# Moving small copies, one convolution tap and three of four recurrence products from VectorE to GpSimd in a two-layer hybrid trunk

**Profiler page.** How to read it: one execution, slowest core, us unless ns; L and a number is a source line. 1 busy time by engine, 2 the same in 40 slices (tenths; PEclk the granted TensorE clock), 3 DMA queues, 4 the chain that set the end, 5 groups by cost and what they waited for, 6 DMA issues and landing times.

```text
span 1366.2 us, 18825 instructions; the slowest of 8 cores (1360.7 to 1366.2 us)
## 1 busy us (share of the span) xinstructions
PE 1307.5 (96%) x6448; PEld 602.7 (44%) x6448; DVE 596.8 (44%) x841; ACT 502.1 (37%) x759; POOL 226.0 (17%) x500
## 2 busy tenths in 40 slices
PE   3887999999999999999999999999999999999997
PEld 1333444444444444444444444444444444444443
DVE  3787645666664344423364335423354222221122
ACT  3667774576763332221143233221143201111110
POOL 3213212011022121011022113011022102000000
PEclk9998999999999999999999999999999999999999
DMA  9999997777488539844568429944468439962022
GB/s 209 191 168 206 208 184 176 139 123 124 85 227 181 148 92 185 140 77 78 101 184 185 138 88 169 156 72 84 85 176 182 129 108 170 170 103 50 30 94 93
DMA packets 52077, 188.09 MB, mean 138 GB/s; under 512 B 6032, under 2 KB 6160, under 8 KB 51728
## 3 DMA queue, kind: packets, MB, share of 16 engines
q0 software_dynamic: 29520, 106.57, 47.9%
q1 hardware_dynamic: 22320, 80.26, 17.8%
q10 hardware_dynamic: 144, 0.05, 0.0%
HBM read 259.87 MB, written 33.55 MB: 215 GB/s over the span
## 4 chain that ended last, share of the span: by engine, by line
PE 88%; DMA 5%; DVE 3%; issue 2%; POOL 1%; ACT 1%; DVEq 0%; SPq 0%; ACTq 0%; POOLq 0%
PE psum L868 43%; PE psum L933 22%; PE psum L877 11%; PE psum L921 7%; PE psum L901 2%; DMA wring<-w_sc 2%; PE psum L943 2%; DMA WORK<-x 1%; DMA wring<-w_dn 1%; DMA GAIN<-gains 1%; DVE WORK L1108 0%; DVE A L1194 0%; PE psum L911 0%; DVE psum L1103 0%; POOL STAT L1271 0%
## 5 line engine op out<-in xcount | busy, mean ns | idle before, releaser
L868 PE MATMUL psum<-XN,wring 128*128 128x512 bf16 x2816 | 634.2, 379 | 4.5 <-DVE A L1124 3.5
L868 PEld LDWEIGHTS psum<-XN,wring 128*128 128x128 bf16 x2816 | 273.6, 98 | 329.8 <-issue 6.8
L933 PE MATMUL psum<-wring,A 128*128 128x512 bf16 x1408 | 307.5, 379 | 0.6 <-DMA wring<-w_dn 0.6
L1124 DVE TENSOR_TENSOR A<-A,psum 128x512 bf16<-128x512 bf16 x176 | 120.3, 685 | 292.9 <-PE psum L868 282.4
L877 PE MATMUL psum<-XN,wring 128*128 128x512 bf16 x896 | 218.2, 393 | 15.0 <-DVE Y L1198 6.8
L983 ACT ACTIVATE A<-psum 128x512 bf16<-128x512 f32 x176 | 105.0, 597 | 315.9 <-PE psum L868 315.5
L933 PEld LDWEIGHTS psum<-wring,A 128*128 128x128 bf16 x1408 | 136.9, 98 | 163.0 <-issue 1.1
L1103 DVE TENSOR_TENSOR psum<-psum,GAIN 128x1024 f32<-128x1024 f32 x64 | 78.9, 1232 | 283.2 <-ACT WORKB L964 283.2
L964 ACT ACTIVATE WORKB<-psum 128x1024 bf16<-128x1024 f32 x64 | 65.5, 1024 | 341.9 <-PE psum L933 254.9
L877 PEld LDWEIGHTS psum<-XN,wring 128*128 128x128 bf16 x896 | 88.0, 101 | 127.7 <-issue 33.3
L921 PE MATMUL psum<-wring,Y 128*128 128x512 bf16 x512 | 116.1, 380 | 3.3 <-DVE Y L1172 3.3
(11 more groups left out here) (116 smaller groups left out, 604.4 us busy)
## 6 DMA issues: line engine op xcount, KB each, us to landing
wring<-w_gu POOLq DMA_DIRECT2D x96, 512.0 KB, 16.6
hbuf<-WORK SPq DMA_DIRECT2D x48, 512.0 KB, 4.1
WORK<-hbuf SPq DMA_DIRECT2D x48, 512.0 KB, 4.7
wring<-w_dn POOLq DMA_DIRECT2D x44, 512.0 KB, 6.5
WORK<-x SPq DMA_DIRECT2D x32, 512.0 KB, 10.5
wring<-w_outs POOLq DMA_DIRECT2D x20, 512.0 KB, 7.1
wring<-w_sc POOLq DMA_DIRECT2D x12, 768.0 KB, 27.6
out<-WORK SPq DMA_DIRECT2D x16, 512.0 KB, 2.9
```

The lines of the kernel that those rows point to most:

```text
L868: ins = e.matmul(ps(s.bank), lhsT=W[:, c, s.up * P:(s.up + 1) * P], rhs=XN[s.half][:, c, toks(s.tile)], start=(c == 0), stop=(c == KC - 1))
L933: ins = e.matmul(ps(it.pair + q), lhsT=A[it.b // 4][:, c, blk(it.b % 4)], rhs=W[:, c % 2, q * NT:(q + 1) * NT], start=(c == 0), stop=(c == ...
L1124: e.tensor_tensor(out=a, in0=a, in1=ps(s.bank), op=ALU.mult).then_inc(sems["up"], 1)
```

**Timings so far.**

- time, median of 3: 1368.29 us
- the profiled execution's own time, and its span: 1367.81 us, 1366.2 us
- busy share PE / DVE / ACT / POOL: 96% / 44% / 37% / 17%
- PE busy in tenths, 40 slices: 3887999999999999999999999999999999999997
- DVE busy in tenths, 40 slices: 3787645666664344423364335423354222221122
- POOL busy in tenths, 40 slices: 3213212011022121011022113011022102000000
- DMA busy in tenths, 40 slices: 9999997777488539844568429944468439962022
- L964 Square behind a projection, 128x1024, mean: 1024 ns
- L1103 gain product, 128x1024, mean: 1232 ns
- L1108 scale and residual add, 128x1024, mean: 1284 ns

**Reference program.**

```python
def even_mixer(h, ...):                       # layer 0
    z = h @ w_in
    xa, ga, bg, cg, hs = split(z, 5 x 512 columns)
    xa = causal_dwconv(xa, conv_w) + conv_b   # 4 taps
    ya = rg_lru(xa, ...) * gelu(ga)           # scan h_t = a_t h_(t-1) + b_t
    yb = bg * causal_dwconv(cg * hs, sc_conv_w)   # 3 taps
    return concatenate([ya, yb]) @ w_out

def reference(x, ...):                        # x: (8, 2048, 1024) float32
    h = x
    for layer in range(2):                    # layer 1 has odd_mixer (pooling, spatial gate)
        m = mixer(rms_norm(h, pre_mix))
        h = h + rms_norm(m, post_mix)
        f = (silu(n @ w_gate) * (n @ w_up)) @ w_down    # n = rms_norm(h, pre_ffn), hidden 2816
        h = h + rms_norm(f, post_ffn)
    return h
```

**Patch.** On GpSimd, in place of VectorE: the copies into and out of the carries of both convolutions and of the scan, the first tap of the short convolution, and the product with the gelu for channel groups 0, 1 and 2 (group 3 stays). The post-mixer and pre-FFN norm weights of layer 0 are loaded in turn 2 of the mixer, and the first behind a count of TensorE, instead of in turn 1. The last output block of the run is computed one half of its columns after the other, with its square, gain product, residual add and store by halves. Several numbers of the order are changed.

```diff
 NWS = 40
+GAINS_AFTER = 2
 EARLY = 17
-KEPT = 9
+KEPT = 10
 SETUP_PARTS = 3
-LOADS_AFTER = (2, 5, 6, 7)
-WRI_AFTER = 5
+LOADS_AFTER = (2, 4, 7, 7)
+WRI_AFTER = 3
...
-OUT_SLOTS = 9
+OUT_SLOTS = 11
 NORM_LAG = 3
 MIX_FROM = 0
 MIX_TO = 44
-NORM_EVERY = (1, 0, 0, 1, 1, 0)
-ALONE_LINE = "xa0 cv0 | ri1 ix1 th1 | cg0 | bg0 | hs0 ex1 pp0 sc0 bx1 sq1 | ga1 ge1 yl1"
+NORM_EVERY = (1, 1, 1, 1, 1, 0)
+ALONE_LINE = "xa0 | ri1 th1 ix1 cv0 | cg0 | hs0 pp0 | bg0 bx1 ex1 sc0 sq1 | ga1 ge1 yl1"
...
-            if i == 1:
-                self.set_gain(POST_MIX, 0)
+            if i == GAINS_AFTER:
+                self.set_gain(POST_MIX, 0, ("pe", self.n["pe"]))
...
+        self.add("gain", slot=slot, l=l, after=behind or self.gain_xn[slot])
...
+        s["y"] = "ylru" if s.j == 3 else "yg"
+        self.count(s, **{s.y: 1})
+        self.give_up(((s.y, s[s.y]), ("carh", s.carh)), s.XC, s.R)
...
-                    for c in range(HC):
+                    order = itertools.product(range(2), range(HC)) if it.halved else ((q, c) for c in range(HC) for q in range(2))
+                    for q, c in order:
                         unit_landed(s.units[c // 2])
                         W = unit_view(s.units[c // 2], D)
-                        for q in range(2):
-                            ins = e.matmul(ps(it.pair + q), lhsT=A[it.b // 4][:, c, blk(it.b % 4)], rhs=W[:, c % 2, q * NT:(q + 1) * NT],
-                                           start=(c == 0), stop=(c == HC - 1))
-                            if c == HC - 1:
-                                ins.then_inc(sems["pe"], 1)
+                        ins = e.matmul(ps(it.pair + q), lhsT=A[it.b // 4][:, c, blk(it.b % 4)], rhs=W[:, c % 2, q * NT:(q + 1) * NT],
+                                       start=(c == 0), stop=(c == HC - 1))
+                        if c == HC - 1:
+                            ins.then_inc(sems["pe"], 1)
...
+                elif k == "post2" and s.it.halved:
+                    it = s.it
+                    dve.wait_ge(f"c_gain{it.post}", loaded_gains[it.post])
+                    cols = [slice(q * NT, (q + 1) * NT) for q in range(2)]
+                    for q in range(2):
+                        dve.wait_ge("ssq", it.sq1 - 1 + q)
+                        e.tensor_tensor(out=ps(it.pair + q), in0=ps(it.pair + q), in1=GAIN[:, it.post, cols[q]],
+                                        op=ALU.mult).then_inc(sems["mn"], 1)
+                    dve.wait_ge("mn", it.mv)
+                    dve.wait_ge("rstd", it.rs1)
+                    dve.wait_ge(it.loaded[0], it.loaded[1])
+                    for q in range(2):
+                        e.scalar_tensor_tensor(out=hst(it.slot)[:, cols[q]], in0=ps(it.pair + q), scalar=STAT[:, it.st1, 2:3],
+                                               in1=hst(it.slot)[:, cols[q]], op0=ALU.mult,
+                                               op1=ALU.add).then_inc(sems["hres"], 1)
...
-                elif k == "lru_xa":
-                    s = s.s
-                    XA = tmp(s.XA)
-                    own()
-                    dve.wait_ge("carx", s.carx - 1)
-                    dve.wait_through(s.XAf)
-                    step_done(e.tensor_copy(out=XA[:, 0:3], in_=CARX[:, s.j, 0:3]))
-                    own()
-                    dve.wait_ge("xa", s.xa)
-                    e.tensor_copy(out=CARX[:, s.j, 0:3], in_=XA[:, NT:NT + 3]).then_inc(sems["carx"], 1)
...
+                    dve.wait_ge("vself", 4)
                     dve.wait_ge("carh", s.carh - 1)
                     e.tensor_tensor_scan(out=HS[:, 0:NT], data0=tmp(s.XA)[:, 0:NT], data1=I, initial=CARH[:, s.j:s.j + 1],
                                          op0=ALU.mult, op1=ALU.add).then_inc(sems["hs"], 1)
-                    dve.wait_ge("hs", s.hs)
-                    e.tensor_copy(out=CARH[:, s.j:s.j + 1], in_=HS[:, NT - 1:NT]).then_inc(sems["carh"], 1)
-                elif k == "lru_y":
+                elif k == "lru_y" and s.s.y == "ylru":
                     s = s.s
                     dve.wait_ge("hs", s.hs)
                     dve.wait_ge("ge", s.ge)
@@ -1174,23 +1191,18 @@
                 elif k == "sc_pp":
                     s = s.s
                     PP, CV = tmp(s.PP), tmp(s.CG)
-                    own()
-                    dve.wait_ge("carp", s.carp - 1)
                     dve.wait_through(s.PPf)
-                    step_done(e.tensor_copy(out=PP[:, 0:2], in_=CARP[:, s.j, 0:2]))
                     dve.wait_ge("cg", s.cg)
                     dve.wait_ge("pe", s.phs)
                     e.tensor_tensor(out=PP[:, 2:2 + NT], in0=CV[:, 0:NT], in1=ps(s.bhs), op=ALU.mult).then_inc(sems["pp"], 1)
-                    own()
-                    dve.wait_ge("pp", s.pp)
-                    e.tensor_copy(out=CARP[:, s.j, 0:2], in_=PP[:, NT:NT + 2]).then_inc(sems["carp"], 1)
                 elif k == "sc":
                     s = s.s
                     PP, CV = tmp(s.PP), tmp(s.CG)
-                    e.tensor_scalar(out=CV[:, 0:NT], in0=PP[:, 0:NT], scalar1=vc(VC_SCW + s.j), scalar2=None,
-                                    op0=ALU.mult).then_inc(sems["scv"], 1)
+                    dve.wait_ge("carp", s.carp)
+                    dve.wait_ge("sct", s.sct)
                     for t in range(1, 3):
-                        dve.wait_ge("scv", s.scv - 3 + t)
+                        if t > 1:
+                            dve.wait_ge("scv", s.scv - 1)
                         e.scalar_tensor_tensor(out=CV[:, 0:NT], in0=PP[:, t:t + NT], scalar=vc(VC_SCW + 4 * t + s.j),
                                                in1=CV[:, 0:NT], op0=ALU.mult, op1=ALU.add).then_inc(sems["scv"], 1)
                     dve.wait_ge("scv", s.scv)
@@ -1296,6 +1308,54 @@
                 elif k == "constants":
                     e.dma_start(out=SGW[:], in_=sgwT[:]).then_inc(sems["c_sgw"], 16)
                     e.dma_start(out=POOLW[:], in_=pool_w[:]).then_inc(sems["c_poolw"], 16)
+                elif k == "lru_xa":
+                    s = s.s
+                    XA = tmp(s.XA)
+                    pool.wait_ge("vself", 4)
+                    pool.wait_ge("carx", s.carx - 1)
+                    pool.wait_through(s.XAf)
+                    e.tensor_copy(out=XA[:, 0:3], in_=CARX[:, s.j, 0:3]).then_inc(sems["xh"], 1)
+                    pool.wait_ge("xa", s.xa)
+                    pool.wait_ge("xh", s.xh)
+                    e.tensor_copy(out=CARX[:, s.j, 0:3], in_=XA[:, NT:NT + 3]).then_inc(sems["carx"], 1)
+                elif k == "lru_scan":
+                    s = s.s
+                    pool.wait_ge("hs", s.hs)
+                    e.tensor_copy(out=CARH[:, s.j:s.j + 1], in_=tmp(s.R)[:, NT - 1:NT]).then_inc(sems["carh"], 1)
+                elif k == "lru_y" and s.s.y == "yg":
+                    s = s.s
+                    pool.wait_ge("hs", s.hs)
+                    pool.wait_ge("ge", s.ge)
+                    e.tensor_tensor(out=Y[:, s.j, toks(s.t)], in0=tmp(s.R)[:, 0:NT], in1=tmp(s.XC)[:, 0:NT],
+                                    op=ALU.mult).then_inc(sems["yg"], 1)
+                elif k == "sc_pp":
+                    s = s.s
+                    PP, CV = tmp(s.PP), tmp(s.CG)
+                    pool.wait_ge("vself", 4)
+                    pool.wait_ge("carp", s.carp - 1)
+                    pool.wait_through(s.PPf)
+                    e.tensor_copy(out=PP[:, 0:2], in_=CARP[:, s.j, 0:2]).then_inc(sems["ph"], 1)
+                    pool.wait_ge("pp", s.pp)
+                    pool.wait_ge("ph", s.ph)
+                    e.tensor_copy(out=CARP[:, s.j, 0:2], in_=PP[:, NT:NT + 2]).then_inc(sems["carp"], 1)
+                elif k == "sc_tap":
+                    s = s.s
+                    pool.wait_ge("c_vec", 16)
+                    e.tensor_scalar(out=tmp(s.CG)[:, 0:NT], in0=tmp(s.PP)[:, 0:NT], scalar1=vc(VC_SCW + s.j), scalar2=None,
+                                    op0=ALU.mult).then_inc(sems["sct"], 1)
...
+                elif s.kind == "hstore" and s.it.halved:
+                    it = s.it
+                    for q in range(2):
+                        sp.wait_ge("hres", it.hv + q)
+                        e.dma_start(out=rows(out, it)[:, q * NT:(q + 1) * NT],
+                                    in_=hst(it.slot)[:, q * NT:(q + 1) * NT]).then_inc(sems[f"st{it.slot}"], 16)
...
```

More of the change, by code:

```diff
@@ L71 @@
                "ypool")
-DVE_SIGNALS = ("setup", "vself", "mask", "mn", "hres", "xn", "up", "carx", "cv", "xcb", "ix", "bx", "hs", "carh", "ylru", "pp", "carp",
+DVE_SIGNALS = ("setup", "vself", "mask", "mn", "hres", "xn", "up", "cv", "xcb", "ix", "bx", "hs", "ylru", "pp",
                "scv", "ysc", "carq", "lev", "pb", "vn", "t1", "yu")
-POOL_SIGNALS = ("ident", "ms", "rstd")
+POOL_SIGNALS = ("ident", "ms", "rstd", "xh", "carx", "ph", "carp", "sct", "carh", "yg")
 class Step(dict):
@@ L391, in beside_outputs, with set_gain @@
         return both
-    def set_gain(self, slot, l):
```

(58 more changed lines are left out.)

1 line of the change is left out of this document (added).

**Estimate beforehand.** VectorE's in-order chain was taken to bound the first half's mixer, with TensorE setting the pace overall; 1368.3 - 5.4 (mixer) - 1.1 (tail) = 1361.8 us, with 1351 to 1369 us in 8 cases of 10.

**Effect.** Run time stayed within half a per cent, up by 0.33%.

The changed kernel took 1371.53 us (median of 20 runs), the kernel before, on the same chip, 1368.03 us: a ratio of 1.0033 [1.0018, 1.0049]. The medians differ by 3.5 us, to the slower side; 1361.8 us was predicted. The profiled execution took 1371.62 us with a span of 1370.1 us. (Now and then an execution of either kernel is disturbed and takes some 2 to 18% longer; the ratios leave those out.)

What follows compares the result with a forecast made beforehand.

Steps and rivals of the forecast that it cites:

- Where the kernel was bound: First half's mixer alone, 40 to 140 us: 19.3 of TensorE's 19.7 us idle end on a VectorE result.
- The relief of VectorE by 10.8 us: First half's mixer: copies (5.1 us), first tap (2.9) and products (2.8) leave VectorE, some 10.8 of 80.9 us.
- Half of it comes back, 5.4 us: First half's mixer: slower GpSimd versions, added hand-overs and full DMA queues leave 5.4 of the 10.8 us as gain.
- The second half's mixer gains nothing, since TensorE has no gap there: Second half's mixer, beside the feed-forward: no gain, because TensorE has no gap there.
- the reordered line counts at zero: Order of the steps: the reordered line, like the later gain loads, was counted at zero.
- The tail, 1.1 us: Last block: halving the Square (1.0 us) and gain product (1.2 us) shortens the chain behind the last matmul by 1.1 us.
- The rival, weight loads held up in GpSimd's program order, 1374 us: GpSimd's waits delay weight loads, TensorE waits for weights, 6 us lost, 1374 us; slower by over 0.2% had chance 0.11.

**Why the prediction was wrong.**

The prediction said 1361.8 us, faster by 6.5 us; the kernel became slower, 1371.5 us against 1368.0. **The main cause is the work given to GpSimd beyond the first half's small copies.** With the order, the halved tail and the first half's carry copies as changed, but the first tap, the products and the second half's copies back on VectorE, the kernel took 1365.6 us where the changed kernel took 1371.1 and the kernel before 1368.5 on the same chip (ratios 0.9974 [0.9963, 0.9984] and 1.0022 [1.0011, 1.0033]); it is called the better kernel below. In the profiles 3.7 us of this were there when the first mixer ended, and up to there only the tap and the products differ.

- **Where the kernel was bound: right.** In the first half's mixer TensorE waited for VectorE's in-order chain. Every large wait of that stage still ended on VectorE after the change.
- **The relief of VectorE by 10.8 us (5.1 for copies, 4.9 by the rows of all five kinds, 2.9 for the first tap, 2.8 for products): half of it.** Between 40 and 140 us VectorE's busy time fell by 5.7 us, from 80.9 to 75.2. The prediction subtracted what left and took the rest as unchanged. But the second and third tap grew from 751 to 1070 ns on average and the scan from 1286 to 1499, 5.7 us together. They are long exactly where they run together with GpSimd: in the profile of the changed kernel, over the eight cores, 233 of these taps ran clear of a GpSimd product, with a mean of 740 ns, and 23 ran beside one for over 0.1 us, with a mean of 1947; 100 scans ran clear of the GpSimd tap at 1284 ns, 28 beside it took 1583. With only the copies on GpSimd no tap was above 755 ns and no scan above 1286. The Trainium skill, "SBUF — State Buffer", section "Who interferes with whom", says that a VectorE instruction with two SBUF inputs contends with a GpSimd instruction that reads SBUF, since its second input comes through a read interface that the two engines share. The trace agrees that they contend (1947 against 740 ns), though not in whom it delays (last section).
- **"Half of it comes back, 5.4 us": this step failed.** To the end of the first mixer (445 matmuls' worth of TensorE work) the changed kernel took 154.7 us against 154.3: nothing came back, and in the better kernel it was 150.2. TensorE's idle time shows both sides: behind the first 60 us it fell by 1.9 us, so some relief arrived, and in the first 60 us it rose by 2.7. The step had no term for what GpSimd does with the moved work, only the word "slower". A tap that VectorE does in 0.48 us takes 1.57 to 1.63 on GpSimd and lies in the same chain, between the product ahead of the convolution and its second tap; from that product to the convolution's result one piece took 6.97 us, and 5.62 with the tap back inside VectorE's chain. And what stands behind a moved operation in GpSimd's program waits with it: between 40 and 140 us GpSimd idled 31.1 us in front of one kind of two-column copy, and in the opening the root of a norm, whose sum was ready at 36.6 us, was computed at 40.1, with VectorE and then TensorE waiting for it. With everything on VectorE TensorE's idle time in the first 60 us was 25.7 us, as before the change (25.6); in the changed kernel it was 28.3, and 28.1 with the opening's order numbers put back. The small copies alone already show most of that: with nothing else moved it was 27.0 on the chip of that 25.7, and 27.8 in the better kernel.
- **"The second half's mixer gains nothing, since TensorE has no gap there": true for a gain, but the stretches up to its output projection lost 2.6 us.** A stage in which TensorE never waits can still be made to wait. 1.5 us are one wait near 390 us: a one-column copy of the scan's last column, now on GpSimd, holds a down-projection weight load until the scan is done, 2.4 us later than without; the load falls together with the reload of x, which takes 5.9 us instead of 4.2, and the residual add and the output projection wait for x. The wait took 1.5 to 2.0 us in the mean over the cores whenever the second half's copies were on GpSimd, alone or with the rest, and 0.03 us or less in the three kernels that had the new order and these copies on VectorE. Another 0.9 us came with the new order in every kernel that had it, with everything on VectorE as well, and 0.7 us or more were won in the long rest of the run in all of these; so "the reordered line counts at zero" was nearly right in sum. Which of the order's numbers does either was not separated.
- **The tail, 1.1 us: 0.66, and by another path.** From the last matmul to the end it fell from 9.69 to 9.03 us. The prediction took the chain of Square, gain product, residual add and store for the one that ends the run. That chain did get shorter, by 1.4 us to the landing of the last store, but the end hangs on GpSimd's closing drain instruction, 7.45 us in every profile, and so on its last root: that root came 0.66 us sooner, through the half Square (0.69 for 1.12 us with the reading of its sum) and its earlier start. The half gain product is off that path.
- **The rival, weight loads held up in GpSimd's program order, 1374 us: the nearer story.** Its price was too high and its victim partly another: besides one weight load it was the roots of the norms that stood behind the moved work, and TensorE met the late weight load as a late x, not as a late weight.

What stays open is how much of the loss in the first mixer comes through TensorE's clock, and whether the moved work costs as much everywhere. Of the 3.7 us between the changed and the better kernel at the end of the first mixer, TensorE was idle for only 1.1; for 2.6 it was busy longer with the same matmuls, at the 1.2 GHz level for 24.6 us instead of 16.2. In the last 94 matmuls' worth of that mixer, 32.8 us long, the changed kernel's granted clock was at that level for 9.1 to 13.7 us, with TensorE idle for 7.9 us, and that of the kernel before for 5.7 to 8.0, with 5.9 us idle (three profiles each). In that stretch VectorE also waited 2.4 to 6.3 us, by core, for a reload of x, issued at 104 to 110 us and landed at 120 to 127; in the better kernel these waits were 1.4 to 5.7 us. What makes the clock fall was not separated from the moved work.

On another, quicker chip no loss appeared. The kernel with everything moved in the first half took as long to the end of the first mixer there as the one with nothing moved (150.3 and 150.5 us), and copies alone 149.2. The kernel with all the moved work and the opening's old order numbers took 1366.0 us there, 1.0000 [0.9989, 1.0010] of the kernel before, and 150.9 to the end of the first mixer. The changed kernel was not run on that chip, and this one not on the chips that show the loss; so it stays open whether the moved work costs 5.5 us only together with the opening's new order, or only on some chips. On a third chip the changed kernel's ratio was 1.0006 [0.9983, 1.0030], which does not tell a loss from none. In the second half, copies, tap and products were not put back one by one; only the wait near 390 us is pinned to the copies.

**What to carry to other kernels.**

Before moving an elementwise operation to GpSimd, price it there (here 1.6 us for a tap that VectorE did in 0.48, 1.3 for a product of 0.69), ask whether it stays in the same chain of dependences, and what else stands behind it in GpSimd's program: roots, weight loads. Look at the operations that *stay* on the relieved engine as well; if their mean rises, the two engines hinder each other and the subtraction is worth less than it says. Of the moved work the first half's tiny copies were the only part left in the faster kernel; that they gained anything over moving nothing is not shown, since the two were not run on one chip.

**What the runs showed of the hardware that was not expected.**

- A VectorE tap beside a GpSimd product is the one that is stretched, also when it began first: in the piece shown, the second of the two taps runs from 132.52 to 134.80 us, and the product starts at 132.97 and keeps its 1.27 us. In three profiles of the changed kernel there are 74 such pairs, in all of which the tap began first; it took 1908 ns on average, against 740 alone, and the product 1302, against 1277 over all products. The section of the Trainium skill named above says that issue order decides which of the two is blocked; going by the order in which the records begin, the trace does not show it for this pair. It agrees for a VectorE product with two inputs in SBUF that begins ahead of a GpSimd tap: in the 24 such cases with a scan behind the product, the tap took 2030 ns instead of 1561.
- One-input work was no cheaper on GpSimd than two-input work: 1.57 to 1.63 us for the tap (3.3 times VectorE) and 1.28 to 1.31 for the product (1.9 times). The Trainium skill, "GPSIMD Engine Reference", section "4.1 Engine selection", calls one-input operations roughly line-rate and two-input ones about twice as slow; the second agrees here, the first does not.
- The end of the program hung on GpSimd, not on the last store. Its closing drain instruction took 7.45 us in each of the eleven profiles, so the program ended some 7.1 us after the last root, while the last store had landed 2.6 us before the end in the kernel before and 3.2 to 3.4 us in the changed one. Why the drain takes that long is not shown.
- The cores come in pairs: one core of a pair (0 and 1, 2 and 3, ...) ends after the other, by 4.2 us in the mean over 133 executions of the kernels here and by 3 to 6 us in seven cases of ten; two cores of different pairs differ by 3.0 us in the mean. In the profile of the kernel before, by core:

```profile
core 2: 1360.7 us, clock 0.990
core 3: 1364.8 us, clock 0.988
core 4: 1366.2 us, clock 0.990
core 5: 1360.7 us, clock 0.992
```

Since the metric is the slowest core, means over the eight cores (1363.6 us before, 1366.6 after) compare two kernels better than any one core.
